# Attention in pairs of heads with diagonal products for the transposes, and expert tokens in column quarters

## The edit

Attention: the 60 units become 30, each a pair of heads that lie in different halves of the array's rows. The scores of the two heads alternate and go to banks 2 * (n % 2) and the next one; their outputs alternate between columns 0 to 63 and 64 to 127 of one bank. POOL no longer scales the probabilities; it multiplies the identity by the two rows of reciprocals (`inverse_diag`), and PE multiplies the unscaled probabilities by this diagonal matrix, which transposes and scales at once. The transposed probabilities go to banks 4 and 5, one for each head. ACT copies and exponentiates head by head, the copy first. DVE makes one reciprocal for both heads and one copy of 128 rows per pair (two of 64 for window heads), one turn later than before. Buffers are doubled to match, and `Ssb` now lies over `nrm` and `swap`.

Experts: in gate, up and down the latent tokens of an expert stand as two groups of 32 columns for each half of the output, so that four column quarters hold one expert's latent products, as the context products do. Results then lie by output half in the rows, and by expert in the columns. The scatter has four rounds in place of eight; a round has four latent products of 64 rows (two experts, two halves) and two context products. The next `down` waits until three of the four rounds are added. SP waits for all four `used` counters before each piece.

Cut to its core:

```diff
-                def normalize(n):
-                    w = width(ATT[n])
...
+                def inverse_diag(n):
                     pool.wait_ge(sem["att_r"], l * INCS["att_r"] + n + 1)
...
+                    if n >= 2:
+                        pool.wait_ge(sem["att_t"], l * INCS["att_t"] + 2 * (n - 1))
+                    nc.gpsimd.tensor_tensor(diag[:, n % 2, :, :], ident.unsqueeze(1).to_broadcast([P, 2, P]),
+                                            stats[:, n % 4, 2, :].unsqueeze(2).to_broadcast([P, 2, P]), ALU.mult).then_inc(sem["att_d"], 1)
...
                 for n in range(len(ATT) + 2):
-                    if n < len(ATT):
-                        exp(n)
-                    if n >= 2:
-                        pt(n - 2)
+                    for e in range(2):
+                        if n >= 2:
+                            pt(n - 2, e)
+                        if n < len(ATT):
+                            exp(n, e)
...
+                    for i in range(len(parts[0])):
+                        for e in range(2):
+                            last = mm(*parts[e][i], start=True, stop=True)
...
                 def probs_T(n):
-                    pe.wait_ge(sem["att_pn"], l * INCS["att_pn"] + n + 1)
...
-                        last = nc.tensor.transpose(bank(2 + n % 2)[:, P * i:P * i + P], Pb[:, n % 3, P * i:P * i + P], ident)
...
+                    pe.wait_ge(sem["att_d"], l * INCS["att_d"] + n + 1)
+                    for e in range(2):
+                        if n >= 1:
+                            pe.wait_ge(sem["att_ptc"], l * INCS["att_ptc"] + 2 * (n - 1) + e + 1)
+                        for i in range(width(ATT[n]) // P):
+                            last = mm(bank(4 + e)[:, P * i:P * i + P], Pb[:, n % 3, e, P * i:P * i + P], diag[:, n % 2, e, :], start=True, stop=True)
+                        last.then_inc(sem["att_t"], 1)
...
                             k = 2 * r + kk
-                            for f in range(2):
-                                for e in range(2):
-                                    mm(bank(y + f)[64 * e:64 * e + 64, :], x[:, k, 64 * e:64 * e + 64],
-                                       ring[:, slots[e], kk, 512 * f:512 * f + 512], start=k == 0, stop=k == KD - 1)
+                            for e in range(2):
+                                for f in range(2):
+                                    for i in range(2):
+                                        mm(bank(y + e)[64 * f + 32 * i:64 * f + 32 * i + 32, :], x(k, e, i),
+                                           ring[:, slots[e], kk, 512 * f:512 * f + 512], start=k == 0, stop=k == KD - 1)
...
-                    for k in range(KD):
-                        if k >= 2:
-                            pe.wait_ge(sem["scattered"], l * INCS["scattered"] + KD * n + k - 1)
-                        mm(bank(6 + k % 2), ye[:, k * P:(k + 1) * P], selT_lat, start=True, stop=True)
...
+                    for j in range(4):
+                        if j >= 2:
+                            pe.wait_ge(sem["scattered"], l * INCS["scattered"] + 4 * n + j - 1)
...
+                        lat, ctx_bank = (2, 0) if j % 2 == 0 else (6, 5)
+                        for e in range(2):
+                            for f in range(2):
+                                mm(bank(lat + f), ye[64 * f:64 * f + 64, 512 * e + P * j:512 * e + P * j + P], selT_lat[64 * f:64 * f + 64, e, :],
+                                   start=e == 0, stop=e == 1)
```

More of the change, by code:

```diff
@@ L336, in program @@
         RW_TILE = [[0, 1, 2, 3, 4], [3, 2, 1, 0, 4]]
[L338 to L349, removed]
+        ATT = [("na", (2 * p, 2 * p + 1), j) for p in range(3) for j in range(4)]
+        ATT += [("sw", (i, i + 3), b) for i in range(3) for b in range(4)]
+        ATT += [("cna", (2 * p, 2 * p + 1), 0) for p in range(3)]
+        ATT += [("csw", (i, i + 3), 0) for i in range(3)]
         def width(u):
-            kind, h, j = u
+            kind, heads, j = u
             return {"na": 384, "sw": 384 if j in (0, 3) else 512}.get(kind, 128)
@@ L1042, in scores @@
[L1042 to L1045 removed]
+                                parts[-1].append((o[:, own + P:own + 2 * P], q, k[:, (j + 1) * P:(j + 2) * P]))
+                    for i in range(len(parts[0])):
+                        for e in range(2):
+                            last = mm(*parts[e][i], start=True, stop=True)
+                            if i == len(parts[0]) - 1:
+                                last.then_inc(sem["att_s"], 1)
@@ L1046, in values @@
+                def values(n, h):
+                    kind, heads, j = ATT[n]
                     f = HD * h if kind in ("na", "cna") else 384 + HD * (h // 3)
@@ new lines, in inverse_sum, with merged @@
+                def inverse_sum(n):
+                    dve.wait_ge(sem["att_p"], l * INCS["att_p"] + 2 * (n + 1))
+                    V.reciprocal(stats[:, n % 4, 2, :], stats[:, n % 4, 1, :]).then_inc(sem["att_r"], 1)
+                def merged(n):
+                    kind, heads, j = ATT[n]
+                    dve.wait_ge(sem["att_o"], l * INCS["att_o"] + 2 * (n + 1))
+                    src = bank(6 + n % 2)[:, 0:P]
+                    tokens = slice(LAT, TOK) if kind in ("cna", "csw") else slice(P * j, P * j + P)
@@ L1484, in _ @@
-                for n in range(len(ATT) + 3):
+                        dst = mixT[:, heads[0] // 2, 0:LAT].rearrange("p (r j c) -> p r j c", r=8, j=4)[:, :, j, :]
+                        last = V.tensor_copy(dst, src.rearrange("p (r c) -> p r c", r=8))
+                    elif kind == "cna":
+                        last = V.tensor_copy(mixT[:, heads[0] // 2, tokens], src)
+                    else:
+                        for h in heads:
+                            hb = HD * (h % 2)
+                            last = V.tensor_copy(mixT[hb:hb + HD, 5 + h // 2, tokens], src[hb:hb + HD, :])
@@ L1485, in _ @@
+                    last.then_inc(sem["att_oc"], 1)
+                for n in range(len(ATT) + 4):
                     if n < len(ATT):
```

243 lines of the change are left out of this document (117 added, 126 removed).

## The computation

```python
def neighbourhood_attention(q, k, v, k_ctx, v_ctx, rpb):      # 6 heads of 64; 8 x 64 grid
    s_win = jnp.einsum('bhrjqd,bhrjkcd->bhrjqkc', qb, kg).astype(F32) * scale
    s_win = jnp.where(col_ok[:, :, None, :], s_win + bias, NEG_INF)
    s_ctx = jnp.einsum('bhnd,bhld->bhnl', q, k_ctx).astype(F32) * scale
    pr = jax.nn.softmax(jnp.concatenate([s_win, s_ctx], axis=-1), axis=-1).astype(v.dtype)
    o = jnp.einsum('bhrjqkc,bhrjkcd->bhrjqd', p_win, vg) + jnp.einsum('bhrjql,bhld->bhrjqd', p_ctx, v_ctx)
...
def expert_choice(h, w_router, w_gate, w_up, w_down):         # 16 experts, 64 latent and 16 context tokens each
    gate, idx = lax.top_k(jnp.swapaxes(aff, 1, 2), cap)
    xe = h[bi, idx]
    he = jax.nn.silu(jnp.einsum('becd,edf->becf', xe, w_gate)) * jnp.einsum('becd,edf->becf', xe, w_up)
    ye = jnp.einsum('becf,efd->becd', he, w_down) * gate[..., None].astype(h.dtype)
    return jnp.zeros_like(h).at[bi, idx].add(ye)
```

## The kernel as it stood

| | |
|---|---|
| median of 3 runs | 3027.39 us (3014.69 to 3042.88) |
| the profiled execution | 3012.86 us |
| its span, first to last instruction | 3010.8 us |
| granted TensorE clock, mean | 0.92 of 2.4 GHz |
| PE, PEld, DVE, ACT, POOL busy | 2759.3, 1439.8, 811.6, 642.5, 287.3 us |
| HBM traffic | 524 MB, 174 GB/s over the span |

### Its profile

How to read it: one execution, slowest core, us unless ns; L and a number is a source line. 1 busy time by engine, 2 the same in 40 slices (tenths; PEclk the granted TensorE clock), 3 DMA queues, 4 the chain that set the end, 5 groups by cost and what they waited for, 6 DMA issues and landing times.

```text
span 3010.8 us, 47763 instructions
## 1 busy us (share of the span) xinstructions
PE 2759.3 (92%) x19722; PEld 1439.8 (48%) x19722; DVE 811.6 (27%) x2198; ACT 642.5 (21%) x1408; POOL 287.3 (10%) x492
## 2 busy tenths in 40 slices
PE   6978999899969999999997889998998699999998
PEld 3567775576522333333354777655764233333333
DVE  1365441224130111111134564313332201111112
ACT  3223224324120000000032332243332010000000
POOL 0022200133000000000000222002320000000000
PEclk9979899659979999999998899995699899999999
DMA  5112213001249888888641122210012698888884
GB/s 233 56 44 86 86 51 99 32 1 56 84 146 375 325 325 323 323 326 315 233 170 42 58 100 73 74 62 32 1 71 84 231 377 322 317 332 325 314 322 164
DMA packets 131809, 526.22 MB, mean 175 GB/s; under 512 B 11136, under 2 KB 15744, under 8 KB 121024
## 3 DMA queue, kind: packets, MB, share of 16 engines
q1 hardware_dynamic: 127968, 511.05, 45.1%
q0 software_dynamic: 3680, 12.85, 1.3%
HBM read 513.11 MB, written 10.75 MB: 174 GB/s over the span
## 4 chain that ended last, share of the span: by engine, by line
PE 81%; DVE 10%; SPq 3%; DMA 2%; issue 2%; ACT 1%; POOL 1%; DVEq 0%; POOLq 0%
PE psum L1161 23%; PE psum L1172 12%; PE psum L798 5%; PE psum L1094 5%; PE psum L1206 4%; PE psum L1071 4%; PE psum L997 3%; PE psum L896 2%; PE psum L1060 2%; PE psum L1024 2%; SPq L400 1%; PE psum L832 1%; PE psum L886 1%; DVE arena L1360 1%; PE psum L866 1%
## 5 line engine op out<-in xcount | busy, mean ns | idle before, releaser
L1161 PE MATMUL psum<-arena 128*64 128x512 f32 x3072 | 705.7, 601 | 1.7 <-ACT arena L692 1.7
L1161 PEld LDWEIGHTS psum<-arena 128*64 128x64 f32 x3072 | 204.7, 137 | 481.4 <-issue 479.6
L1172 PE MATMUL psum<-arena 128*32 128x512 f32 x3072 | 369.4, 598 | 0.0
L1557 DVE TENSOR_TENSOR arena<-arena,psum 128x1024 f32<-128x1024 f32 x16 | 19.5, 1221 | 1001.1 <-PE psum L1172 1001.1
L1172 PEld LDWEIGHTS psum<-arena 128*32 128x32 f32 x3072 | 80.1, 109 | 270.8 <-issue 270.8
L997 PE MATMUL psum<-hT,stream 128*128 128x512 f32 (+1 forms) x640 | 176.2, 434 | 1.4 <-DMA stream<-in_w_in 1.3
L798 PE MATMUL psum<-hT,stream 128*128 128x128 f32 (+1 forms) x576 | 162.8, 444 | 4.0 <-ACT hT L554 4.0
L1094 PE MATMUL psum<-mixT,stream 128*128 128x128 f32 (+1 forms) x512 | 143.2, 439 | 0.0
L1206 PE MATMUL psum<-arena 128*128 128x512 f32 x256 | 138.5, 623 | 4.9 <-issue 3.6
L997 PEld LDWEIGHTS psum<-hT,stream 128*128 128x128 f32 x640 | 98.1, 191 | 78.4 <-issue 76.5
L1071 PE MATMUL psum<-arena 128*64 128x128 f32 x672 | 134.2, 351 | 0.0
(11 more groups left out here) (272 smaller groups left out, 3253.8 us busy)
## 6 DMA issues: line engine op xcount, KB each, us to landing
arena<-in_w_gate SPq DMA_DIRECT2D x128, 1024.0 KB, 6.6
arena<-in_w_up SPq DMA_DIRECT2D x128, 1024.0 KB, 6.7
arena<-in_w_down SPq DMA_DIRECT2D x128, 1024.0 KB, 6.7
stream<-in_ada_w SPq DMA_DIRECT2D x32, 1024.0 KB, 4.8
stream<-in_w_in SPq DMA_DIRECT2D x24, 1024.0 KB, 4.9
arena<-in_ada_w SPq DMA_DIRECT2D x16, 1024.0 KB, 12.5
stream<-in_w_out SPq DMA_DIRECT2D x8, 1024.0 KB, 5.1
hrows<-mixT SPq DMA_DIRECT2D x10, 512.0 KB, 2.6
```

The costliest lines, as they stand in the source:

```text
L1161: mm(bank(y + f)[64 * e:64 * e + 64, :], x[:, k, 64 * e:64 * e + 64], ring[:, slots[e], kk, 512 * f:512 * f + 512], start=k == 0, stop=k = ...
L1172: last = mm(bank(y_c)[32 * g:32 * g + 32, :], x_c(k, e), ring[:, slots[e], kk, 512 * f:512 * f + 512], start=k == 0, stop=k == KD - 1)
```

## Measured

The kernel now needs 7.1% less time.

The changed kernel takes 2815.9 us (median of 4, 2811.2 to 2816.8), the kernel before in the same comparison 3032.7 us (3014.7 to 3042.9): a ratio of 0.929, 95% interval [0.926, 0.932]. The profiled execution spans 2814.8 us against 3010.8, 196 us less; the forecast difference was 192.

A forecast was written before the change was run, and what follows sets the result against it. PE was taken to bound both attention and experts. Attention -146, expert steps -53 and scatter +7 gave -192 against the profiled 3012.9 us: 2821, with 0.5% for the median written as 2828; range 2785 to 2900.

The forecast's parts named there:

- main case: Whole kernel: the forecast of 2828 us with its own range 2795 to 2862, given chance 0.66.
- Attention: Attention stage: 100 us a layer against 173, so -73 a layer and -146 in all.
- Shape changes in attention: Attention: three changes of array shape, 0.17 us each, 0.52 us once per pair instead of per head.
- The clock: Attention: 10 us at the low clock at the start, costing 5 us, and 1.00 after.
- The wait on POOL's diagonal: Attention, ahead of the diagonal products: a chain of some 3 us that fits, narrowly.
- Rival B: Attention: another engine paces, a pair at 3.75 us instead of 3.13; 2850, with the 0.5% 2864; chance 0.13.
- Step: Experts: a step goes from 5.44 to 5.16 us by dropping shape changes; 192 steps, -53 us.
- C: Experts: the step keeps its 5.44 us, shape change not being the cost; 2874, with the 0.5% 2888; chance 0.05.
- D: Experts: quarters sharing moving data do not run four at once; +650, about 3520 us; chance 0.02.
- DMA: Expert steps: 406 GB/s needed against 386, lag at most 3 us before the next gap, so hidden.
- Scatter: Experts: four rounds, 10.0 us for 9.7; +0.3 x 16 = +5, and +2 for the layers' last rounds.
- From the execution to the median: Last step of the sum: 0.5%, the earlier median's excess over its profiled execution, added to 2821, written as 2828.

The follow-up runs named there:

- e6: The changed kernel with transposes in place of the diagonal products, the division by the sum left out: 2781.2 us (one run).
- e3: The kernel before, each 128-row block running its halves then its quarters, so four shape changes a step instead of two: 3086.0 us, 1.019.
- e5: The kernel before with its transposes of probabilities written as products with the identity: 2970.2 us, 0.980.
- e9: The changed attention with transposes and POOL scaling both heads' probabilities; experts of before with only latent products in quarters: 2792.6 us, 0.921.
- e4: The kernel before in the block order of e3, with latent and context products both in quarters: 2985.3 us, 0.988.
- e1: The changed attention with the expert part of the kernel before (products in halves, eight scatter rounds): 2858.7 us, 0.945.
- e7: The changed kernel with all of the first head's products before the second's in scores and outputs: 2839.4 us, 0.937.
- e11: The kernel of e10 with DVE scaling both heads' probabilities and POOL adding only biases: 2779.3 us, 0.917.
- e10: The kernel of e9, but POOL scales the first head's probabilities and DVE the second's: 2788.2 us, 0.921.

## Looking back

### Why the prediction was right

It put 2828 us and 2815.9 came, 0.4% less, inside the main case's own range; the difference between the profiled executions was forecast at −192 and is −196. That is closer than its terms: attention brought 9 us more than forecast and the steps 2 more, the scatter cost 3 more, and 4 us lie where nothing was forecast.

- **Attention.** Forecast 100 us, measured 95.0 and 95.1. Neighbourhood pairs: 3.13 forecast, 3.19 measured. The twelve window pairs: 42.8 forecast, 42.4 measured (first reductions at 602.86 to 645.23). So halves, and one product as two instructions of 0.108 us, were sized rightly from rows of other stages. The 5 us over lie in the last two terms: the clock was low for 3.4 and 6.8 us where 10 were taken (1.7 and at most 3.4 us lost, not 5), and start and context pairs together took about 12.6 us (95.0 less 12 × 3.19, 42.4 and 1.7), not 15. These are mis-sized terms, not a wrong mechanism.
- **Shape changes in attention**, forecast at 0.17 us each three times a pair, were not measured alone. What the pair of 3.20 us has over its 24 × 0.108 is 0.60, 0.20 each, and so the pair is 0.07 over the forecast; in e6 it is 0.52, 0.17 each. e3's 0.14 for the experts' kind would make the pair 3.04, so the forecast was nearer.
- **The clock.** That both halves and real products would lift it was right as a pair of reasons, and the text left open which; e5 and e6 show that either does. Of attention's 78 us a layer some 49 are the clock's. e5's unit takes 2.52 us at the high clock (600.44 to 602.96) with three instructions more than a unit of the kernel before, and by e6 three cost 0.37: 2.15 us for 3.88, so that the 109 us would be 60. This is worked out, not run. The other 29 are the halves' gain less the 18 us of diagonals.
- **The wait on POOL's diagonal** was called narrow and is 2.8 us in the whole kernel, at the first pair of a layer and in small context pairs. Rival B, another engine as the pace, did not come in this kernel. PE's pair falling to 2.46 did not bring it either (e6, with the same work on POOL). It came in e9, where POOL has 1.47 us of scaling a pair in place of the diagonal.
- **Step.** 5.16 forecast, 5.15 measured; that the 0.28 was the change of shape is shown by e3 and e4. Rivals C and D are out.
- **DMA.** Hidden, as said; share 1.01 and 395 GB/s in the steps (the 386 taken as the limit was read at 0.98), no stall, and pairs 76.4 us apart for 76.
- **Scatter.** +0.3 a pair forecast, +0.5 measured: a round is 2.56 us on PE, not 2.5, and PE sets it (DVE idles 0.63 us a round). The layer's end cost 1.5, not 1.1.
- **From the execution to the median.** Two things went wrong in the last step. 0.5% on 2821 is 2835, not the 2828 that was written, a slip of 7 us that happened to help. And the 0.5% itself did not carry over: the changed kernel's median is 1 us under its profiled execution (2815.9, 2816.8). Taken rightly the forecast would have been 19 us high, 15 of them by this carry-over and 4 by the sum; so that it came within 12 us is in part luck. Before's excess goes with its wandering clock (last section), of which the changed kernel has little.

### What to carry over

A stage in which TensorE is always busy can still run at half speed: read the granted clock by stage first, and treat narrow tiles and transposes in one unit as suspects. Price packed products from a stage of the same kernel that has them, in groups of instructions that start together; put products that can share the array next to each other in program order; and count 0.14 to 0.20 us for each change of tile shape, so one shape for neighbouring products is worth having even where it adds instructions. Where packing makes TensorE quicker, scaling the operand on VectorE was cheaper than a product with a diagonal matrix; splitting it between VectorE and GpSimd at the same time gained less than VectorE alone.

### What was unexpected of the hardware

- **The clock of the kernel before wanders.** In 40 runs it took 3011 to 3049 us with a mean granted clock from 0.921 down to 0.908, in step (correlation −0.98). 0.013 of clock over 3030 us is 79 us more at half speed. At 2.15 us of work for 3.88, as in attention, each of these costs 0.45: 35 us of the spread of 38. Profiles of kernels with its attention show where: 109, 116 or 130 us low in one stage. Kernels with the early rise spread less: e1 and e7 by 1.7 and 2.3 us, the changed kernel by 5.6, e11 at most, by 15.5. The profiles show one execution each, so that the stretches in attention make the spread is inferred.
- **Halves pair by themselves**, rows and columns alike, where one head has at most two products ahead of the other; beyond that only two products of each overlap (e7).
- **DVE beside POOL**: 1.37 us for what takes 0.48 alone at 512 columns (e10, e11), while reductions from PSUM keep their 0.54 us.
- **Rises from a low clock** came after 3.4, 6.8 or 10.2 us with the same code in different layers and runs; why is open.
